# High and low parts of `act` side by side: two matmuls in place of three, with the two halves of a bank added on reading

## The chip, the core and the metric

The kernel runs on one core of a Trainium2 chip, as one launch. The metric is the device time of that launch in microseconds (us). TensorE multiplies matrices into PSUM, a memory of eight banks of 512 fp32 columns on each of 128 partitions; VectorE (DVE in the profile), ScalarE (ACT) and GpSimd (POOL) work on vectors; SyncE (SP) issues the DMAs that bring the weights. The engines run side by side and wait for each other only through semaphores.

## What is computed

Two transformer blocks of two layers each on a sequence of 256 tokens and a width of 1024, batch 1, all in fp32. The first block has token pooling with a latent attention, a neighbourhood attention, cross-attention to a memory, and MLPs with a squared ReLU. The second has SwiGLU layers (inner width 2816), a gated linear recurrence, and a dilated attention, each followed by a layer norm. Cut to the parts in which the changed projections stand (`rg_out` and `do` are the projections by `w_out` and `w_o` at the end of the recurrence and of the dilated attention):

```python
def squared_relu_mlp(h, w1, w2):
    a = jax.nn.relu(h @ w1)
    return (a * a) @ w2

def swiglu(x, w_in, w_out):
    gate, up = jnp.split(x @ w_in, 2, axis=-1)
    return (jax.nn.silu(gate) * up) @ w_out

# first block, layer i
    x = x + jnp.concatenate([a, b], axis=-1) @ w_out_e[e]     # even: out_e
    x = x + c @ w_out_o[o]                                    # odd: out_o
    x = x + memory_cross_attention(...)                       # ends in o @ w_o: mo0, mo1
    x = x + squared_relu_mlp(rms_norm(x, ff_norm_g[i]), w_ff1[i], w_ff2[i])
# second block
    x = layer_norm(ALPHA * x + 0.5 * swiglu(...), ...)        # fo00, fo01, fo10, fo11
    x = layer_norm(ALPHA * x + mix, ...)                      # rg_out, do
```

## The kernel before

**Layout.** Activations lie with features on the partitions: a tensor of width 1024 is 8 chunks of 128 partitions by 256 tokens (`S` = 256). A projection computes output chunk m as the sum over contraction chunks k of a 128 × 128 weight block by the 256 columns of input chunk k.

**High and low parts.** The matmuls take the type fp32r. To keep fp32's accuracy each operand is split in a high part and the rest, and a product is three matmuls into the same 256 columns of one bank (`three`, lines 385 to 389): weight high by input high, weight high by input low, weight low by input high. Inputs of width 1024 lie in `in_hi` and `in_lo`, the results of attention, of an MLP's or SwiGLU's first half and of the recurrence in `act_hi` and `act_lo`, two tensors of up to 22 chunks. The tuples are `ins` and `acts` (line 613).

**Weights.** `STREAM` lists the weight matrices in order of use, cut into units of 1024, 1280 or 1408 columns (8, 10 or 11 blocks of 128). SyncE loads them through a ring of four slots, ScalarE makes the high part `w_hi` (line 904), VectorE the low part `w_lo` (line 1355, `split`). A unit is split four units ahead of its use, when TensorE is done with the slot (`unit_used`).

**Projections.** `project` (lines 391 to 449) runs over output chunks m and contraction chunks k. Output chunk m goes to bank m mod 4, of which it uses the first 256 columns. For chunks past the fourth TensorE waits on `acc_free` until the bank's earlier chunk is read. A projection with up to 11 contraction chunks that must wait for its inputs one by one starts with two or three output chunks side by side (`wide`), so that it can follow the inputs. `ff2_*` and `fo*` have two units for each output chunk and 16 and 22 contraction chunks; `out_e`, `out_o`, `mo0`, `mo1` and `do` have 8, `rg_out` has 10. All have 8 output chunks.

**Reading the banks.** VectorE reads each finished chunk. In the first block `add_to_x` (line 1410) adds it to `x`, in the second `into_y` (line 1710) adds it to `y`, which holds the scaled `x`. That operation releases the bank (`acc_free`), and others wait for the same semaphore: ScalarE's `next_input` (line 925), which makes the high part of the next projection's input, GpSimd's `squares` (line 1886), which sum the squares for the norm, and in the second block GpSimd's `norm_sums` (line 1966) and ScalarE's `ln_squares` (line 1210). VectorE goes through a projection in `units` (line 1358), in program order: add of a finished chunk, split of the next weight unit, and in `out_e`, `out_o`, `mo*` and the last `ff2` of a layer the low part of the next input (`input_low`, line 1376, `in_lo`). After chunk 4 of a projection that ends in a layer norm, `into_y` also subtracts a first mean from all eight chunks (lines 1722 to 1731). `link` (line 1344) makes VectorE wait for its own operation before it issues the next.

**End of a layer norm's projection** (`into_layer_norm`, line 802). TensorE waits for GpSimd's sum of squares (`sq_sum`) and its sum of the last chunks (`rest_part`), then for the last chunk, and forms mean and variance.

**The other user of the tensors.** `rg_out` reads chunks 10 to 19 of `act`, written in pairs from the recurrence (`lru_hi`, `lru_lo`); `out_mem` hands the memory attention's results on in pairs.

## Time and profile before

| | us |
|---|---|
| runs, median (lowest to highest of 3) | 2052.57 (2046.98 to 2057.17) |
| profiled execution | 2056.56 |
| its span, first to last instruction | 2054.8 |

Mean granted TensorE clock over the span: 0.963 of full speed. A row of a timeline gives the start from the span's begin, the duration, the engine, the line of the kernel, the operation, its output and inputs with their shapes, how many of one kind are merged (x5), and in brackets how long the engine stood idle ahead of it and what released it. A matmul's duration includes the time in which its results leave the array, so successive matmuls overlap in the timeline; the distance of their starts is what each adds to the time. PE is TensorE's matmuls, PEld its weight loads.

### The profile page before, as it was taken

How to read it: one execution, taken by the hardware profiler on the slowest of the kernel's cores; microseconds unless marked ns; L12 is line 12 of the kernel's file. 1: busy time of each engine (PE TensorE's matmuls, PEld its weight loads, DVE VectorE, ACT ScalarE, POOL GpSimd, SP SyncE). 2: the span in 40 equal slices, each digit the busy share in tenths (PEclk: the TensorE clock that was granted, in tenths of full speed). 3: DMA queues.
4: the chain of work that ended last, by engine and by line, in shares of the span. 5: the costliest groups of instructions: out<-in, count | busy, mean ns of one | idle time of the engine just before them, and what ended most of it. 6: DMA issues, size and time to landing. Idle time of an engine off the chain costs nothing.

```text
span 2054.8 us, 38539 instructions
## 1 busy us (share of the span) xinstructions
PE 1944.2 (95%) x14668; PEld 1843.1 (90%) x14668; DVE 1235.4 (60%) x1737; ACT 1018.9 (50%) x1559; POOL 536.7 (26%) x508
## 2 busy tenths in 40 slices
PE   7889999999899999999998879999999999889998
PEld 6757999999559999999998779999999999679998
DVE  5746575564566655555557765555555565966554
ACT  4345554444345544455536746544455443546543
POOL 1122072540123352312213131212022120632212
PEclk9989999999879999999998989999999999989999
DMA  6402355555415355555643435563556545025562
GB/s 229 142 31 91 106 180 183 182 184 164 128 47 164 104 190 181 184 183 184 208 161 125 134 111 174 184 205 124 195 184 193 197 144 181 5 72 156 182 209 78
DMA packets 86458, 312.30 MB, mean 152 GB/s; under 512 B 10048, under 2 KB 15296, under 8 KB 86080
## 3 DMA queue, kind: packets, MB, share of 16 engines
q1 hardware_dynamic: 80928, 304.75, 45.8%
q10 hardware_dynamic: 5408, 5.84, 1.0%
q8 instruction: 87, 1.43, 0.3%
q14 instruction: 35, 0.29, 0.0%
HBM read 309.50 MB, written 1.05 MB: 151 GB/s over the span
## 4 chain that ended last, share of the span: by engine, by line
PE 84%; DVE 9%; ACT 3%; issue 2%; POOL 1%; ACTq 0%; DMA 0%; SPq 0%; DVEq 0%; POOLq 0%
PE pt L387 24%; PE pt L388 24%; PE pt L389 24%; DVE w_lo L1355 2%; PE pt L588 1%; PE pt L472 1%; PE pt L476 1%; PE pt L474 1%; PE pt L607 1%; DVE scr L1527 1%; PE pt L597 1%; DVE big L1804 1%; PE pt L725 1%; PE pt L514 1%; ACT w_hi L904 1%
## 5 line engine op out<-in xcount | busy, mean ns | idle before, releaser
L1355 DVE TENSOR_TENSOR w_lo<-raw,w_hi 128x1024 fp32r<-128x1024 f32 (+2 forms) x548 | 706.5, 1291 | 521.8 <-ACT w_hi L904 519.1
L904 ACT ACTIVATE w_hi<-raw 128x1024 fp32r<-128x1024 f32 (+2 forms) x548 | 600.2, 1098 | 760.3 <-PE pt L389 713.7
L387 PE MATMUL pt<-in_hi,w_hi 128*128 128x256 f32 x2688 | 771.0, 287 | 37.2 <-issue 15.6
L388 PE MATMUL pt<-in_lo,w_hi 128*128 128x256 f32 x2688 | 766.4, 285 | 0.0
L389 PE MATMUL pt<-in_hi,w_lo 128*128 128x256 f32 x2688 | 766.2, 285 | 0.0
L387 PEld LDWEIGHTS pt<-in_hi,w_hi 128*128 128x128 f32 x2688 | 522.3, 194 | 42.1 <-issue 35.7
L388 PEld LDWEIGHTS pt<-in_lo,w_hi 128*128 128x128 f32 x2688 | 522.2, 194 | 0.2
L389 PEld LDWEIGHTS pt<-in_hi,w_lo 128*128 128x128 f32 x2688 | 521.9, 194 | 0.0
L387 PE MATMUL pt<-act_hi,w_hi 128*128 128x256 f32 (+1 forms) x1676 | 479.8, 286 | 19.1 <-DVE big L1853 12.0
L388 PE MATMUL pt<-act_lo,w_hi 128*128 128x256 f32 (+1 forms) x1676 | 476.5, 284 | 0.0
L389 PE MATMUL pt<-act_hi,w_lo 128*128 128x256 f32 (+1 forms) x1676 | 476.5, 284 | 0.0
L387 PEld LDWEIGHTS pt<-act_hi,w_hi 128*128 128x128 f32 (+1 forms) x1676 | 323.8, 193 | 21.7 <-DVE big L1853 12.2
L388 PEld LDWEIGHTS pt<-act_lo,w_hi 128*128 128x128 f32 (+1 forms) x1676 | 323.8, 193 | 0.3
L389 PEld LDWEIGHTS pt<-act_hi,w_lo 128*128 128x128 f32 (+1 forms) x1676 | 323.6, 193 | 0.0
L1949 POOL TENSOR_TENSOR act_lo<-scr,act_hi 128x256 f32 x88 | 119.9, 1363 | 491.7 <-ACT act_hi L1261 491.7
L1897 POOL TENSOR_TENSOR y<-x 128x256 f32<-128x256 f32 x48 | 50.0, 1047 | 240.3 <-DVE x L1412 192.2
L1933 POOL TENSOR_TENSOR scr<-scr 128x256 f32<-128x256 f32 x64 | 75.3, 1177 | 136.0 <-ACT act_hi L1146 135.8
L1935 POOL TENSOR_TENSOR act_lo<-scr,act_hi 128x256 f32 x64 | 56.5, 883 | 12.6 <-POOL scr L1933 12.6
L1785 DVE SCALAR_TENSOR_TENSOR scr<-scr,pt 128x256 f32<-128x256 f32 x88 | 37.0, 421 | 30.7 <-PE pt L389 28.7
L588 PE MATMUL pt<-big 128*128 128x256 f32 (+2 forms) x160 | 51.4, 477 | 0.8 <-DVE big L1436 0.8
L904 ACT ACT_TABLE_LOAD x40 | 51.3, 1283 | 0.8
L1960 POOL TENSOR_TENSOR scr<-scr,con 128x512 f32<-128x512 f32 x16 | 17.7, 1105 | 123.8 <-DMA scr<-in_rpb 123.8
(230 smaller groups left out, 1838.4 us busy)
## 6 DMA issues: line engine op xcount, KB each, us to landing
raw<-in_fi SPq DMA_DIRECT2D x176, 512.0 KB, 3.4
raw<-in_ff SPq DMA_DIRECT2D x128, 512.0 KB, 3.4
raw<-in_fo SPq DMA_DIRECT2D x64, 704.0 KB, 4.0
raw<-in_dq SPq DMA_DIRECT2D x24, 512.0 KB, 4.3
raw<-in_mq SPq DMA_DIRECT2D x16, 512.0 KB, 4.2
raw<-in_mo SPq DMA_DIRECT2D x16, 512.0 KB, 3.5
raw<-in_rg_u SPq DMA_DIRECT2D x10, 512.0 KB, 3.4
raw<-in_rg_y SPq DMA_DIRECT2D x10, 512.0 KB, 3.3
```

The source lines that it names most:

```text
L387: nc.tensor.matmul(o, lhs_hi, rhs_hi, start=start, stop=False)
L388: nc.tensor.matmul(o, lhs_hi, rhs_lo, start=False, stop=False)
L389: return nc.tensor.matmul(o, lhs_lo, rhs_hi, start=False, stop=stop)
L472: nc.tensor.matmul(o, in_hi[:, k, ts], w_hi[:, u % RING, w], start=(k == 0), stop=False)
L588: mm = nc.tensor.matmul(pt[:, h % banks, t * S:t * S + S], q(h, n)[:, t * P:t * P + P], k(h, n), start=(n == 0), stop=(n == parts - 1))
L904: nc.scalar.activation(w_hi[:, u.slot(), w], raw[:, u.slot(), w], ACT.Copy).then_inc(hi_split, 1)
L1355: v.tensor_tensor(w_lo[:, u.slot(), w], raw[:, u.slot(), w], w_hi[:, u.slot(), w].bitcast(F32), ALU.subtract).then_inc(lo_split, 1)
L1785: v.scalar_tensor_tensor(out=act_c[p.base % 2], in0=act_b[p.base % 2], scalar=0.25, in1=pt[:, m.base % 4, 0:S], op0=ALU.mult, op1=ALU.mult ...
L1897: g_.tensor_tensor(y[:, k, :], src[:, k, :], src[:, k, :], ALU.mult).then_inc(sq_made if summed else sq_ready, 1)
L1933: g_.tensor_tensor(sq, r, r, ALU.mult).then_inc(sq_tmp, 1)
L1935: g_.tensor_tensor(act_lo[:, m(), :], sq, act_hi[:, m(), :].bitcast(F32), ALU.subtract).then_inc(act_ready, 1)
L1949: g_.tensor_tensor(act_lo[:, m(), :], act_c[j % 2], act_hi[:, m(), :].bitcast(F32), ALU.subtract).then_inc(act_ready, 1)
```

## The change

`act_hi` and `act_lo` become two views of one tensor `act_both`, in which the 256 columns of a chunk's high part and the 256 of its low part are neighbours. For the twelve projections that read `acts`, all output chunks but the last use `halves`: one 512-column matmul of the weight's high part by both, into the whole bank (high product in columns 0 to 255, low product in 256 to 511), and one 256-column matmul of the weight's low part by the input's high part into the first half. VectorE adds both halves when it reads the bank: a second add behind the first, linked, and only this second one releases the bank. The last chunk of each projection keeps the three matmuls and the single add. Where pairs of chunks of `act` were addressed as one run of 512 columns, they are now addressed as two runs of 256.

```diff
--- before.py
+++ after.py
@@ -176,8 +176,8 @@
         spare = sb("spare", [P, DC, S])
         in_hi = sb("in_hi", [P, DC, S], F32R)
         in_lo = sb("in_lo", [P, DC, S], F32R)
-        act_hi = sb("act_hi", [P, FC, S], F32R)
-        act_lo = sb("act_lo", [P, FC, S], F32R)
+        act_both = sb("act_both", [P, FC, 2, S], F32R)
+        act_hi, act_lo = act_both[:, :, 0, :], act_both[:, :, 1, :]
         big = sb("big", [P, 40, S])
         scr = sb("scr", [P, 2304])
         par = sb("par", [P, NPARAM])
@@ -388,6 +388,11 @@
                 nc.tensor.matmul(o, lhs_hi, rhs_lo, start=False, stop=False)
                 return nc.tensor.matmul(o, lhs_lo, rhs_hi, start=False, stop=stop)
 
+            def halves(b, lhs_hi, lhs_lo, both, start, stop):
+
+                nc.tensor.matmul(pt[:, b, :], lhs_hi, both.rearrange("p t s -> p (t s)"), start=start, stop=False)
+                return nc.tensor.matmul(pt[:, b, 0:S], lhs_lo, both[:, 0, :], start=False, stop=stop)
+
             def project(name, kc, src, wait_src=None, after=None, each=None, first_k=0, pending=0,
                         follows=False, wide=2):
 
@@ -395,7 +400,13 @@
                 upm = 2 if kc > 11 else 1
                 nb = 4
                 kpu = kc // upm
-                s_hi, s_lo = src
+
+                def step(m, b, hi, lo, k, start, stop):
+                    if src is acts and m < m_n - 1:
+                        return halves(b, hi, lo, act_both[:, first_k + k], start, stop)
+                    s_hi, s_lo = src
+                    return three(pt[:, b, 0:S], hi, lo, s_hi[:, first_k + k, :], s_lo[:, first_k + k, :], start, stop)
+
                 if m0 and not follows:
 
                     pe.wait_ge(acc_free, m0 - pending)
@@ -411,9 +422,7 @@
                             u = Pos(u0 + j)
                             if kq == 0:
                                 pe.wait_ge(lo_split, u(1))
-                            mm = three(pt[:, j, 0:S], w_hi[:, u.slot(), w], w_lo[:, u.slot(), w],
-                                       s_hi[:, first_k + kq, :], s_lo[:, first_k + kq, :],
-                                       kq == 0, kq == kc - 1)
+                            mm = step(0, j, w_hi[:, u.slot(), w], w_lo[:, u.slot(), w], kq, kq == 0, kq == kc - 1)
                             if kq == kc - 1:
                                 mm.then_inc(unit_used, 1)
                     if each:
@@ -428,7 +437,6 @@
                             continue
                         m = Pos(m0 + k + j, i, size)
                         b = (k + j) % nb
-                        o = pt[:, b, 0:S]
                         if k + j >= nb or follows:
 
                             pe.wait_ge(acc_free, m(1 - nb))
@@ -441,9 +449,7 @@
 
                                     pe.wait_ge(*wait_src(kq))
                                 w = slice(kk * P, kk * P + P)
-                                mm = three(o, w_hi[:, u.slot(), w], w_lo[:, u.slot(), w],
-                                           s_hi[:, first_k + kq, :], s_lo[:, first_k + kq, :],
-                                           kq == 0, kq == kc - 1)
+                                mm = step(k + j, b, w_hi[:, u.slot(), w], w_lo[:, u.slot(), w], kq, kq == 0, kq == kc - 1)
                             mm.then_inc(unit_used, 1)
                         if each and k + j > 0:
                             each(Pos(k + j - 1, i, size))
@@ -1111,7 +1117,7 @@
                 return go
 
             def out_mem(h):
-                return pt[:, 7 - 2 * (h % 2), :], chunks(act_hi, 2 * h, 2), chunks(act_lo, 2 * h, 2)
+                return pt[:, 7 - 2 * (h % 2), :].rearrange("p (n s) -> p n s", n=2), act_hi[:, 2 * h:2 * h + 2, :], act_lo[:, 2 * h:2 * h + 2, :]
 
             attend("mla", MLA_HEADS, exps_plain, 512, out_64("mla"))
             units("out_e", after=next_input("xa0"))
@@ -1307,7 +1313,7 @@
 
             def lru_hi(p):
                 act.wait_ge(lru_out, p + 1)
-                nc.scalar.activation(chunks(act_hi, RC + 2 * p, 2), chunks(big, 2 * p, 2), ACT.Copy
+                nc.scalar.activation(act_hi[:, RC + 2 * p:RC + 2 * p + 2, :], big[:, 2 * p:2 * p + 2, :], ACT.Copy
                                      ).then_inc(act_hi_ready, 1)
 
             for k in range(RC):
@@ -1409,6 +1415,8 @@
 
             def add_to_x():
                 def go(m):
+                    if m.base < DC - 1:
+                        link(v.tensor_tensor(x[:, m(), :], x[:, m(), :], pt[:, m.base % 4, S:2 * S], ALU.add))
                     v.tensor_tensor(x[:, m(), :], x[:, m(), :], pt[:, m.base % 4, 0:S], ALU.add
                                     ).then_inc(acc_free, 1)
                 return go
@@ -1647,7 +1655,7 @@
                 return go
 
             def out_mem(h):
-                return pt[:, 7 - 2 * (h % 2), :], chunks(act_hi, 2 * h, 2), chunks(act_lo, 2 * h, 2)
+                return pt[:, 7 - 2 * (h % 2), :].rearrange("p (n s) -> p n s", n=2), act_hi[:, 2 * h:2 * h + 2, :], act_lo[:, 2 * h:2 * h + 2, :]
 
             attend("mla", MLA_HEADS, maxes_plain, norms_full, out_64("mla"), first=mla_norms)
             units("out_e", before=add_to_x(), after=input_low("xa0", x))
@@ -1715,10 +1723,14 @@
                     if b == 0 and n:
                         dve.wait_ge(ln_out, DC * n)
                     if b <= FIRST_MEAN:
-                        v.scalar_tensor_tensor(out=y[:, b, :], in0=x[:, b, :], scalar=ALPHA, in1=o,
-                                               op0=ALU.mult, op1=ALU.add).then_inc(acc_free, 1)
+                        e = v.scalar_tensor_tensor(out=y[:, b, :], in0=x[:, b, :], scalar=ALPHA, in1=o,
+                                                   op0=ALU.mult, op1=ALU.add)
                     else:
-                        v.tensor_tensor(y[:, b, :], y[:, b, :], o, ALU.add).then_inc(acc_free, 1)
+                        e = v.tensor_tensor(y[:, b, :], y[:, b, :], o, ALU.add)
+                    if b < DC - 1:
+                        link(e)
+                        e = v.tensor_tensor(y[:, b, :], y[:, b, :], pt[:, b % 4, S:2 * S], ALU.add)
+                    e.then_inc(acc_free, 1)
                     if b == FIRST_MEAN:
                         dve.wait_ge(mean_ready, n + 1)
                         link(v.tensor_scalar(ln_shift, pt[:, 4, 0:S], -1.0 / (FIRST_MEAN * P), None, ALU.mult))
@@ -1937,8 +1949,8 @@
 
             def lru_lo(p):
                 pool.wait_ge(act_hi_ready, ACT0["lru"] + p + 1)
-                g_.tensor_tensor(chunks(act_lo, RC + 2 * p, 2), chunks(big, 2 * p, 2),
-                                 chunks(act_hi, RC + 2 * p, 2).bitcast(F32), ALU.subtract).then_inc(act_ready, 1)
+                g_.tensor_tensor(act_lo[:, RC + 2 * p:RC + 2 * p + 2, :], big[:, 2 * p:2 * p + 2, :],
+                                 act_hi[:, RC + 2 * p:RC + 2 * p + 2, :].bitcast(F32), ALU.subtract).then_inc(act_ready, 1)
 
             def swiglu_lo(l, f):
                 name = f"fi{l}{f}"
```

## Rows read from the trace of the kernel before

**Rows 1.** Page, part 1: busy us (share of the span) and instructions by engine.

```profile
PE 1944.2 (95%) x14668; PEld 1843.1 (90%) x14668; DVE 1235.4 (60%) x1737; ACT 1018.9 (50%) x1559; POOL 536.7 (26%) x508
```

**Rows 2.** Groups by line and shape, TensorE: count, busy us, mean ns, idle.

```profile
L387 PE MATMUL pt<-act_hi,w_hi 128*128 128x256 f32 x1660 | 475.1, 286 | 19.1 <-DVE big L1853 12.0 <-DVEq L1811 5.0 <-DVEq L1817 2.2
...
L387 PEld LDWEIGHTS pt<-act_hi,w_hi 128*128 128x128 f32 x1660 | 321.2, 194 | 21.7 <-DVE big L1853 12.2 <-issue 7.9 <-DVEq L1817 1.3
```

**Rows 3.** Timeline of TensorE in `mo1`: start us, duration us, engine, line, operation.

```profile
700.04 0.28 PE L387 MATMUL pt<-act_hi,w_hi 128*128 128x256 f32 x1
...
703.64 0.28 PE L387 MATMUL pt<-in_hi,w_hi 128*128 128x256 f32 x1
```

**Rows 4.** Table of stretches, in `ff1_00` to `ff1_01`.

```profile
core 0: us, PE busy (x) PEld busy (x) DVE busy (x) ACT busy (x) POOL busy (x), PEclk, DMA share, GB/s
300.00:400.00 100.00, 100.00 (x835) 100.00 (x835) 54.92 (x63) 43.27 (x55) 40.72 (x40) 1.00 0.57 186
```

**Rows 5.** Timeline of TensorE in `mem_v`, 512 columns.

```profile
44.17 0.39 PE L472 MATMUL pt<-w_hi,in_hi 128*128 128x512 f32 x1
...
48.70 0.39 PE L476 MATMUL pt<-w_lo,in_hi 128*128 128x512 f32 x1
```

**Rows 6.** Timeline of TensorE, ahead of and behind `kv_v` (512 columns).

```profile
1452.83 0.28 PE L389 MATMUL pt<-in_hi,w_lo 128*128 128x256 f32 x1
1452.94 0.40 PE L472 MATMUL pt<-w_hi,in_hi 128*128 128x512 f32 x1
...
1474.51 0.39 PE L476 MATMUL pt<-w_lo,in_hi 128*128 128x512 f32 x1
1474.73 0.28 PE L387 MATMUL pt<-in_hi,w_hi 128*128 128x256 f32 x1
1474.85 0.28 PE L388 MATMUL pt<-in_lo,w_hi 128*128 128x256 f32 x1
```

**Rows 7.** Groups by line and shape, VectorE: the add into `x`.

```profile
L1412 DVE TENSOR_TENSOR x<-x,pt 128x256 f32<-128x256 f32 x64 | 26.6, 415 | 33.6 <-PE pt L389 33.6
```

**Rows 8.** Timeline of VectorE in `rg_u`: three linked operations of one convolution.

```profile
1098.71 1.51 DVE L1804 SCALAR_TENSOR_TENSOR big<-pt,par,big 128x255 f32<-128x255 f32 x3
```

**Rows 9.** Timeline of VectorE in `ff2_00`.

```profile
343.81 0.42 DVE L1412 TENSOR_TENSOR x<-x,pt 128x256 f32<-128x256 f32 x1 [0.50 <-PE pt L389]
344.96 1.23 DVE L1355 TENSOR_TENSOR w_lo<-raw,w_hi 128x1024 fp32r<-128x1024 f32 x1 [0.73 <-ACT w_hi L904]
```

**Rows 10.** Timeline of VectorE in `out_e`.

```profile
191.10 0.41 DVE L1412 TENSOR_TENSOR x<-x,pt 128x256 f32<-128x256 f32 x1
...
193.33 0.41 DVE L1412 TENSOR_TENSOR x<-x,pt 128x256 f32<-128x256 f32 x1
...
201.44 1.52 DVE L1355 TENSOR_TENSOR w_lo<-raw,w_hi 128x1024 fp32r<-128x1024 f32 x1 [0.40 <-ACT w_hi L904]
...
206.75 0.41 DVE L1412 TENSOR_TENSOR x<-x,pt 128x256 f32<-128x256 f32 x1
...
208.34 0.83 DVE L1383 SCALAR_TENSOR_TENSOR in_lo<-x,par,in_hi 128x256 fp32r<-128x256 f32 x1
```

**Rows 11.** Timeline of TensorE in `mq0`, the first matmul of contraction chunk 7.

```profile
210.89 0.28 PE L387 MATMUL pt<-in_hi,w_hi 128*128 128x256 f32 x1
```

**Rows 12.** Timelines of VectorE, GpSimd and TensorE at the end of `do`.

```profile
1831.37 0.42 DVE L1718 SCALAR_TENSOR_TENSOR y<-x,pt 128x256 f32<-128x256 f32 x1
...
1838.41 0.41 DVE L1721 TENSOR_TENSOR y<-y,pt 128x256 f32<-128x256 f32 x1
...
1838.97 1.58 POOL L1986 TENSOR_TENSOR scr<-y 128x256 f32<-128x256 f32 x1 [2.02 <-DVE y L1721]
...
1843.62 0.61 PE L791 MATMUL pt<-con,spare 128*128 128x1 f32 x4 [3.23 <-POOL spare L1979]
```

**Rows 13.** Timeline of TensorE at the end of `rg_out`.

```profile
1223.78 0.60 PE L791 MATMUL pt<-con,spare 128*128 128x1 f32 x4 [1.10 <-POOL spare L1979]
```

## The prediction

> **What bounds the kernel now.** I read the page's busy times first: TensorE's matmuls cover 95% of the span, the next engine 60% [rows 1]. Busy time is no proof of a bound, because a matmul record is longer than the step from one matmul to the next: the 256-column matmuls on `act` last 286 ns each and there are 1660 of each of the three kinds [rows 2]. So I read the timeline for the step. At the end of `mo1` thirty matmuls of 256 columns start within 3.60 us (from 700.04 to 703.64), 0.1200 us apart, with nothing between them [rows 3]. The table of stretches says the same for a long stage: 835 matmuls in 100 us at a granted clock of 1.00, which is 0.1198 us each [rows 4]. In these stages time is the number of matmuls times their step; neither DMA nor a split of the weights ends a wait there.
>
> **What a matmul costs beyond its columns.** The granted clock of 1.00 is 2.4 GHz, at which 256 columns are 0.1067 us and 512 are 0.2133 us. In `mem_v`, 512-column matmuls of the same number type start 0.2265 us apart (44.17 to 48.70 is 20 steps) [rows 5]. So 256 columns cost 0.1200 and 512 cost 0.2265: both carry about 13 ns on top of the columns. One 512-column matmul in place of two of 256 saves 2 × 0.1200 − 0.2265 = 0.0135 us, one such fixed part. Is this also true where sizes alternate, as the change makes them? No row shows a long alternation, but the two kinds of seam are there: the step from a 256 to the first 512 is 0.11 us, and from the last 512 to the first 256 is 0.22, then 0.12 to the next [rows 6]. Each step is that of the matmul which goes first, so I take 0.2265 + 0.1200 for the new pair against 0.3600 for the old three.
>
> **How many pairs.** The new form runs for the chunks 0 to 6 of the twelve projections that read `act`: four `ff2` with 16 contraction chunks, four `fo` with 22, `out_e`, `out_o`, `mo0`, `mo1` and `do` with 8, `rg_out` with 10. That is 7 × (64 + 88 + 40 + 10) = 1414 pairs, so 1414 matmuls and as many weight loads less. With all of it on the path the change is worth 1414 × 0.0135 = 19.1 us.
>
> **What is added.** VectorE gets a second add for 84 chunks, and a wait on its own first add ahead of it. An add of this form takes 415 ns [rows 7]. The wait is bounded by the linked triple of the convolution, three operations in 1.51 us, 0.50 us each with their waits [rows 8]. So 0.42 to 0.50 us per add, some 37 us in all; I take 0.42, since the linked operations there are longer ones themselves. What is queued behind the waiting add on VectorE is the next split of a weight unit, the low part of the next input, and the accumulator's release, which moves to the second add and is what ScalarE's `in_hi`, GpSimd's squares and sums, and the matmuls four chunks on wait for. The last chunk has one add as before, so no projection's end gets an add of its own.
>
> **`ff2` and `fo`.** In `ff2` an add at 343.81 is followed by 0.73 us of idleness until ScalarE has the next weights, and only then by the split at 344.96 [rows 9]. The second add lies in this hole. A chunk lasts 5.76 us here and 7.92 in `fo` (16 and 22 times 0.36), and the accumulators have three chunks of slack. Cost: nothing. If the hole were gone, 0.42 us would still have to eat a split's lead of several units before TensorE sees it. The last chunk, which gives the earlier chunks' sums and squares 5.8 to 7.9 us to finish, is unchanged. So these 7 × (64 + 88) = 1064 pairs bring their whole 1064 × 0.0135 = 14.4 us.
>
> **The four projections with 8 chunks whose result goes into `x`** (`out_e`, `out_o`, `mo0`, `mo1`; I read `out_e`, `mo0` has the same pattern). Here VectorE also makes `in_lo`, and nearly fills the time: its adds start 2.23 us apart from the first to the second (191.10, 193.33), while TensorE's chunk is 2.88 and becomes 2.77. From the add of chunk 1 at 191.10 to that of chunk 7 at 206.75 it has only a little idleness (the 0.40 before the split at 201.44 is the largest) [rows 10]. Six more adds are 2.5 us; less the idleness (about 0.7) and the earlier chunk ends (0.2 to 0.7), chunk 7's add comes 1.2 to 1.6 us later than now, and with it the last `in_lo`, now from 208.34 to 209.17 (0.83 us) [rows 10]: 210.3 to 210.8. TensorE now wants it at 210.89 [rows 11], and with 7 × 8 × 0.0135 = 0.76 us won would want it at 210.13. A slack of 1.7 us turns into a wait of 0.2 to 0.7 us. I take 0.4: each of the four brings 0.76 − 0.4, together 1.4 us. Bounds: 3.0 (no wait) to about 0.
>
> **`do` and `rg_out`.** Their end isn't set by matmuls. In `do` TensorE waits 3.23 us for GpSimd's sum before it goes on at 1843.62; the chain to it starts at VectorE's add of chunk 5 (1838.41), from which GpSimd's first step at 1838.97 (1.58 us) is released; that add comes late, since chunk 4's at 1831.37 is followed by the recentring of all eight chunks [rows 12]. Chunk 4 ends 5 × 8 × 0.0135 = 0.54 us earlier, but its second add and chunk 5's follow: −0.54 + 0.42 + 0.42 = +0.3. GpSimd's last steps may also run beside a split that is now later (its steps take 0.72 or about 1.6 us): +0.3 to +1.2; I take a loss of 0.5. In `rg_out` the same chain ends a wait of 1.10 us at 1223.78 [rows 13]: −5 × 10 × 0.0135 + 0.84 = +0.2 and up to 0.9 more; I take a loss of 0.3. So the 126 pairs there bring nothing.
>
> **Sum.** 14.4 + 1.4 − 0.5 − 0.3 = 15.0 us, 0.73%. The profiled execution took 2056.56 us (span 2054.8), so it would take 2041.6. It is 4 us above the median of the runs, 2052.57; against that I forecast **2037.6 us**.
>
> **A rule that speaks against it.** The steps are 0.1200 and 0.2265 us [rows 3, 5]. The Trainium skill, "TensorE: Matmul & The Clock Gate", section "Back-to-back issue gap", puts the gap at columns over 2.4 GHz plus 2.5 ns. By it a removed matmul would be worth only 2.5 ns, an estimate of 3.5 us for 1414. This trace has some 13 ns at both widths and disagrees.
> GpSimd's step of 1.58 us in `do` [rows 12] lies partly beside a split. The Trainium skill, "SBUF — State Buffer", section "Who interferes with whom", says that a VectorE instruction with two inputs from SBUF contends with a GpSimd one that reads there, and one with a single SBUF input doesn't. The new add has one of its inputs in PSUM; by this it would delay GpSimd only by what it pushes back.
>
> **Rivals.**
> A. *The fixed part stays:* most of the 13 ns belongs to the change of weights or to the columns and the wide matmul in the pair takes nearly two steps of 256, say 0.237 of the 0.240. Then 1064 × 0.0025 = 2.7 us are won and 0.8 lost again in `do` and `rg_out`: about 2051 us, no change. For it: no row shows alternation over a longer stretch. Against it: both widths [rows 3, 5], and both seams [rows 6].
> B. *VectorE becomes the bound of the six short projections:* the added add and its wait cost 0.5 us, and the backlog goes on into the next stage. At 1 us lost on each of the six, 14.4 − 6 = 8 us are left: 2044 us, within 0.5%. For it: the cadence above [rows 10]. Against it: the slack of 1.7 us at the seam [rows 10, 11], and that the stages behind (`mq`, `ff1`) have no `in_lo` to make.
> C. *All of it arrives:* 19.1 us, 2033.5 us. It needs the GpSimd chain in `do` and `rg_out` to get shorter, which the sum above excludes; it counts to the forecast's range.
> D. *Slower:* the load of the next weights lasts 194 ns [rows 2] and is hidden today behind equal steps. If after a 256-column matmul that follows a 512 one the load shows by more than 13.5 ns, the pair loses. Were it all that exceeds the step, 0.194 − 0.120 = 0.074 us, the 1414 pairs would cost 1414 × (0.074 − 0.0135) = 86 us: 2138 us. Against it: the 256-column step right after the last 512 is 0.12 [rows 6].
>
> **How the numbers follow.** The forecast with C has 0.74, B 0.15, A 0.06, D 0.05. About 0.5% is what a measurement of this kernel can tell from no change, that is 10.3 us: the forecast is faster, A and B are the same, D is slower: 0.74, 0.21, 0.05. Range: at the low end the full 19.1 and the spread of the runs downward (2052.57 − 2046.98 = 5.6): 2028. At the high end B with the spread upward (4.6): 2048. A lies just outside and D far out, together 0.11.
>
> **What would show it.** Right: the wide matmul 0.2265 us ahead of the next one, 0.3465 per pair, and 13254 matmuls instead of 14668; `ff2` 1.5 us shorter each and `fo` 2.1; in `ff2` the split after the two adds still released by ScalarE; in `do` the wait for GpSimd about 4.5 us instead of 3.23; at the seam of `out_e` a first wait on `in_lo` of under 1 us. Wrong: a pair of 0.355 us or more (A, D), new idleness of TensorE on splits or `acc_free` inside `ff2` or `fo`, a seam wait over 1 us (B), or a granted clock below 1.00 in these stages.

## The result, and the profile after

The changed kernel takes 2047.42 us (median of 20 runs, 2041.16 to 2051.62), the kernel before 2053.74 beside it (20 runs, 2046.98 to 2060.11): a ratio of 0.9969, 95% interval 0.9960 to 0.9977. It is faster by 6.3 us; 15.0 were forecast. The span of its profiled execution is 2044.8 us. The stages below are read in one profiled execution of each kernel.

Part 1 of the page of the changed kernel:

```profile
PE 1930.2 (94%) x13254; PEld 1766.3 (86%) x13254; DVE 1276.2 (62%) x1835; ACT 1017.6 (50%) x1559; POOL 533.3 (26%) x508
```

The 1414 matmuls are gone, and VectorE has 40.8 us more to do [rows 1]. The groups by line and shape show the pair (L393, L394) and the two reads of an accumulator (L1419, L1420 into `x`; L1732 into `y`); columns as in [rows 2]:

```profile
L393 PE MATMUL pt<-act_both,w_hi 128*128 128x512 f32 x1414 | 503.3, 401 | 12.0 <-DVE big L1865 12.0
...
L394 PE MATMUL pt<-act_both,w_lo 128*128 128x256 f32 x1414 | 398.0, 281 | 0.0
...
L1420 DVE TENSOR_TENSOR x<-x,pt 128x256 f32<-128x256 f32 x64 | 26.9, 420 | 3.9 <-PE pt L389 2.0
L1419 DVE TENSOR_TENSOR x<-x,pt 128x256 f32<-128x256 f32 x56 | 23.3, 416 | 29.6 <-PE pt L394 29.6
```

The reads cost the 0.42 us that were taken for them, and no new idleness stands at the pair. The step does not show in these means, so here is the timeline of TensorE in `ff2_00` (start, duration, engine, line, operation), to be set against the steps of [rows 3]:

```profile
346.27 0.40 PE L393 MATMUL pt<-act_both,w_hi 128*128 128x512 f32 x1
346.51 0.28 PE L394 MATMUL pt<-act_both,w_lo 128*128 128x256 f32 x1
346.63 0.40 PE L393 MATMUL pt<-act_both,w_hi 128*128 128x512 f32 x1
...
348.39 0.40 PE L393 MATMUL pt<-act_both,w_hi 128*128 128x512 f32 x1
```

From 346.27 to 348.39 there are six pairs in 2.12 us, 0.3533 each, where 0.3465 was forecast and three matmuls took 0.3600. (The expectations below put this pair at 353.5 ns.) The table of stretches, over chunks of `ff2_01`, excludes the clock (columns as in [rows 4]):

```profile
412.00:452.00 40.00, 40.00 (x230) 34.77 (x229) 29.13 (x34) 17.83 (x22) 14.58 (x15) 1.00 0.58 185
```

The other loss is in `do`. Lines of the lists of TensorE's waits (total us, times, longest), first of before, then of the changed kernel:

```profile
PE pt L791 <- POOL spare L1979: 4.3, 2, 3.2
```

```profile
PE pt L797 <- POOL spare L1991: 5.6, 2, 3.9
...
PE pt L813 <- POOL scr L1984: 0.9, 1, 0.9
```

L791 and L797 are the same line, a sum behind `do` and `rg_out` that needs GpSimd's squares; L813 is the matmul of the first mean inside `do`, which did not wait before.

By stage, from the timelines (first matmul of a stage to its last; for `rg_out` and `do` on to the next stage's first), in us:

| stage | before | after | won | forecast |
|---|---|---|---|---|
| `ff2`, each of four | 45.96 | 45.21 | 0.75 | 1.5 |
| `fo`, each of four | 63.66 | 62.35 | 1.31 | 2.1 |
| `out_e`, `out_o` | 23.02 | 22.65 | 0.37 | 0.36 |
| `mo0`, `mo1` | 23.10 | 22.35 | 0.75 | 0.36 |
| `rg_out` | 39.50 | 39.96 | −0.46 | −0.3 |
| `do` | 35.67 | 37.84 | −2.17 | −0.5 |
| `fi11`, behind `do` | 128.10 | 129.04 | −0.94 | 0 |

Together 3.0 + 5.2 + 0.7 + 1.5 − 0.5 − 2.2 − 0.9 = 6.8 us, against 6.3 between the medians. `ff2` and `fo` gave 8.2 of 14.4, `do` took 3.1 with the stage behind it instead of 0.5.

### The profile page after: what moved, and what is told of

Same layout as the page of the kernel before. It is cut to its first block, busy times and chain, and to the rows that moved or that the text cites. A ratio compares the mean times of both kernels' runs of the same rounds, so it can differ in the third digit from the quotient of the medians.

```text
span 2044.8 us, 35889 instructions
## 1 busy us (share of the span) xinstructions
PE 1930.2 (94%) x13254; PEld 1766.3 (86%) x13254; DVE 1276.2 (62%) x1835; ACT 1017.6 (50%) x1559; POOL 533.3 (26%) x508
## 4 chain that ended last, share of the span: by engine, by line
PE 83%; DVE 9%; ACT 4%; issue 3%; ACTq 1%; POOL 1%; DMA 0%; SPq 0%; DVEq 0%; POOLq 0%
PE pt L387 16%; PE pt L388 16%; PE pt L389 16%; PE pt L393 16%; PE pt L394 8%; DVE w_lo L1361 2%; PE pt L478 1%; PE pt L482 1%; PE pt L480 1%; ACTq L1205 1%; DVE scr L1535 1%; PE pt L594 1%; DVE big L1816 1%; ACT w_hi L910 1%; PE pt L731 1%
## 5 line engine op out<-in xcount | busy, mean ns | idle before, releaser
L393 PE MATMUL pt<-act_both,w_hi 128*128 128x512 f32 x1414 | 503.3, 401 | 12.0 <-DVE big L1865 12.0
L394 PE MATMUL pt<-act_both,w_lo 128*128 128x256 f32 x1414 | 398.0, 281 | 0.0
L393 PEld LDWEIGHTS pt<-act_both,w_hi 128*128 128x128 f32 x1414 | 267.7, 189 | 77.9 <-DVE big L1865 12.2
L394 PEld LDWEIGHTS pt<-act_both,w_lo 128*128 128x128 f32 x1414 | 269.1, 190 | 0.2
L1961 POOL TENSOR_TENSOR act_both<-scr,act_both 128x256 f32 x88 | 116.2, 1320 | 496.7 <-ACT act_both L1267 496.7
L1909 POOL TENSOR_TENSOR y<-x 128x256 f32<-128x256 f32 x48 | 56.2, 1176 | 242.3 <-DVE x L1420 193.9
L387 PE MATMUL pt<-act_both,w_hi 128*128 128x256 f32 (+1 forms) x262 | 76.4, 292 | 7.0 <-DVEq L1823 4.9
L388 PE MATMUL pt<-act_both,w_hi 128*128 128x256 f32 (+1 forms) x262 | 75.3, 287 | 0.0
L389 PE MATMUL pt<-act_both,w_lo 128*128 128x256 f32 (+1 forms) x262 | 75.2, 287 | 0.0
L1947 POOL TENSOR_TENSOR act_both<-scr,act_both 128x256 f32 x64 | 55.8, 872 | 15.9 <-POOL scr L1945 15.9
L387 PEld LDWEIGHTS pt<-act_both,w_hi 128*128 128x128 f32 (+1 forms) x262 | 50.8, 194 | 8.7 <-issue 6.6
```

What stands on the lines that cost most here:

```text
L387: nc.tensor.matmul(o, lhs_hi, rhs_hi, start=start, stop=False)
L388: nc.tensor.matmul(o, lhs_hi, rhs_lo, start=False, stop=False)
L389: return nc.tensor.matmul(o, lhs_lo, rhs_hi, start=False, stop=stop)
L393: nc.tensor.matmul(pt[:, b, :], lhs_hi, both.rearrange("p t s -> p (t s)"), start=start, stop=False)
L394: return nc.tensor.matmul(pt[:, b, 0:S], lhs_lo, both[:, 0, :], start=False, stop=stop)
L1909: g_.tensor_tensor(y[:, k, :], src[:, k, :], src[:, k, :], ALU.mult).then_inc(sq_made if summed else sq_ready, 1)
```

## The experiments

Two questions: why does a pair take 0.3533 us in `ff2`, and what does `do` pay for? Beside each time of several runs stands its ratio to the kernel before, measured beside it; the changed kernel's is 0.9969, and 0.001 is 2.1 us. Diffs are against the changed kernel.

**The reads without the wide matmul** (`e1_adds_alone`).

```diff
-                nc.tensor.matmul(pt[:, b, :], lhs_hi, both.rearrange("p t s -> p (t s)"), start=start, stop=False)
+                if start:
+                    ...
+                else:
+                    nc.tensor.matmul(pt[:, b, 0:S], lhs_hi, both[:, 0, :], start=False, stop=False)
+                    nc.tensor.matmul(pt[:, b, S:2 * S], lhs_hi, both[:, 1, :], start=False, stop=False)
```

> The new layout of act and the second adds, but the wide matmul only for the first contraction chunk of an output chunk (84 of them); the others are again three matmuls of 256 columns, the second one into the upper half of the bank. So 84 pairs can win and 1330 can't. Theory (the missing gain is in TensorE's pair, VectorE's adds are hidden but in the six short projections): ff2 and fo within 0.2 us of their length before (45.96 and 63.66 us), total 1 to 3 us above the kernel before. Rival (the adds take the gain): total 6 to 10 us above the kernel before.

Measured: 2058.12 us, ratio 1.0018 (1.0005 to 1.0031), 3.7 us slower. `ff2` 45.91 and `fo` 63.60 are as before, so the reads are hidden there; `do` takes 38.10, `rg_out` 40.64, `fi11` 129.05: 2.4 + 1.1 + 1.0 us more than before. The price is above the 1 to 3 us of the theory and below the rival's 6. The stages that lost are those where GpSimd sums behind the reads, and `fi10` behind `rg_out`: 129.38 us in this trace, 128.17 before and 128.11 in the changed kernel.

**The pair without the reads** (`e2_no_second_add`).

```diff
-                    if m.base < DC - 1:
-                        link(v.tensor_tensor(x[:, m(), :], x[:, m(), :], pt[:, m.base % 4, S:2 * S], ALU.add))
...
-                    if b < DC - 1:
-                        link(e)
-                        e = v.tensor_tensor(y[:, b, :], y[:, b, :], pt[:, b % 4, S:2 * S], ALU.add)
```

> The changed kernel without the second adds: the upper half of the banks isn't read, so the products of the weights' high parts with act's low parts are left out. Theory (TensorE's pair): pairs in ff2 keep their 353.5 ns, ff2 and fo as long as in the changed kernel (45.2 and 62.35), total 1 to 3 us below it. Rival (the adds): total 8 to 10 us below the changed kernel.

Measured: 2042.27 us, ratio 0.9936 (0.9921 to 0.9950). `ff2` and `fo` stay at 45.21 and 62.35 to the hundredth: nothing that VectorE does sets the pair there. `do` falls to 35.19, `rg_out` to 38.96, `fi11` to 128.15: 2.7 + 1.0 + 0.9 us less than in the changed kernel. By the ratios the whole is some 6.8 us below it, between the 1 to 3 us of the theory and the rival's 8 to 10, and with their intervals 3 to 10: the stages decide here, and these three account for 4.6.

**The other half of the bank** (`e3_upper_half`). The narrow matmul writes 256 columns that the wide one ahead of it has just written too; here these are the upper 256 of the bank and not the lower.

```diff
-                return nc.tensor.matmul(pt[:, b, 0:S], lhs_lo, both[:, 0, :], start=False, stop=stop)
+                return nc.tensor.matmul(pt[:, b, S:2 * S], lhs_lo, both[:, 0, :], start=False, stop=stop)
```

> The narrow matmul goes into the upper half of the bank instead of the lower; the sum of the halves is the same. Theory (the rhythm of wide and narrow): pairs and total as in the changed kernel, 353 ns in ff2, within 2 us. Rival (the narrow matmul meets the half that the wide one has just written): pairs of 347 ns everywhere, ff2 44.5 us, total 7 to 9 us below the changed kernel.

Measured: 2049.62 us, ratio 0.9973 (0.9963 to 0.9983), `ff2` 45.21, `fo` 62.35: no change. Which half is written again plays no part.

**All wide matmuls of a unit, then all narrow ones** (`e4_grouped`).

```diff
+                                for kk in range(kpu):
+                                    ...
+                                    nc.tensor.matmul(pt[:, b, :], w_hi[:, u.slot(), kk * P:kk * P + P], both, start=kq == 0, stop=False)
+                                for kk in range(kpu):
+                                    ...
+                                    mm = nc.tensor.matmul(pt[:, b, 0:S], w_lo[:, u.slot(), kk * P:kk * P + P], act_hi[:, first_k + kq, :],
```

> In each weight unit all wide matmuls first (8, 10 or 11), then all narrow ones; the first two chunks of a short projection stay in turns. Theory (what is lost comes from wide and narrow in turns): inside a group wide steps fall to 226.7 ns after some eight, narrow ones are 120, a pair is 347 to 351 on average; ff2 44.6 to 45.0 us, fo 61.7 to 62.0, total 3 to 6 us below the changed kernel. Rival (a wide matmul on act costs 236 by its operand, high and low as neighbours): wide steps stay at 233 to 241 through each group, ff2 45.2 or longer, total as the changed kernel.

Measured: 2040.98 us, ratio 0.9928 (0.9911 to 0.9945). TensorE in `ff2_00`, eight matmuls to a row:

```profile
342.00 2.00 PE L452 MATMUL pt<-act_both,w_hi 128*128 128x512 f32 x8
343.84 1.11 PE L455 MATMUL pt<-act_both,w_lo 128*128 128x256 f32 x8
344.80 0.40 PE L452 MATMUL pt<-act_both,w_hi 128*128 128x512 f32 x1
```

Eight wide ones take 1.84 us, 0.230 each, and eight narrow ones 0.96, 0.120 each: 0.350 a pair, and each `ff2` is at 44.75, each `fo` at 61.90. That is 0.46 and 0.45 us less than in the changed kernel, 3.6 us for the eight; the ratios differ by some 8 us, where 3 to 6 were expected, and their intervals allow 4 to 12. Steady wide matmuls of `mem_v` took 0.2265 [rows 5], so a run of eight pays some 0.03 us for its beginning. That was there to be read in the kernel before, at the seam from `kv_k` to `kv_v`, right behind the two rows that I had read in [rows 6]:

```profile
1453.18 0.40 PE L474 MATMUL pt<-w_hi,in_lo 128*128 128x512 f32 x1
...
1454.11 0.39 PE L476 MATMUL pt<-w_lo,in_hi 128*128 128x512 f32 x1
1454.33 0.39 PE L472 MATMUL pt<-w_hi,in_hi 128*128 128x512 f32 x1
```

From 1452.94 [rows 6] to 1454.11 are five steps in 1.17 us; by the unrounded starts of the trace they are 233, 236, 229, 232 and 231 ns, 0.232 us on average, and only the next is 0.227.

**One fp32 matmul ahead** (`e5_fp32_ahead`). The timeline of the changed kernel in `fo00` shows two rhythms of one and the same code, on either side of the fp32 matmul L813:

```profile
1040.39 0.40 PE L393 MATMUL pt<-act_both,w_hi 128*128 128x512 f32 x1
...
1045.69 0.40 PE L393 MATMUL pt<-act_both,w_hi 128*128 128x512 f32 x1
...
1046.40 0.60 PE L813 MATMUL pt<-scr,con 128*128 128x256 f32 x2
1046.65 0.58 PE L393 MATMUL pt<-act_both,w_hi 128*128 128x512 f32 x1
...
1047.53 0.39 PE L393 MATMUL pt<-act_both,w_hi 128*128 128x512 f32 x1
...
1052.73 0.40 PE L393 MATMUL pt<-act_both,w_hi 128*128 128x512 f32 x1
```

Ahead of L813 fifteen pairs take 5.30 us, behind it 5.20. Over all of chunks 0 to 4 of every `fo` it is 353.3 ns a pair, and 346.7 behind L813, once the first pairs are past. So, with one more such matmul ahead:

```diff
+                if src is acts and upm == 2:
+                    nc.tensor.matmul(pt[:, 5, 0:S], ones, con[:, CCOL["ident"]:CCOL["ident"] + S], start=True, stop=True)
```

> The changed kernel with one more fp32 matmul (128x256, two passes, into a free bank) ahead of each ff2 and fo. Theory (pairs in turns keep one of two rhythms, 353.5 or 346.7 ns, and an fp32 matmul between can move them from one to the other, as the one behind chunk 4 of fo does): ff2's pairs come to 346.7 and ff2 to 44.5 us plus the new matmul's 0.3 to 0.5; in fo the first chunks come to 346.7 and what follows the fp32 matmul behind chunk 4 may fall back to 353.5. Rival (the rhythm belongs to the projection and its data): ff2 stays at 353.5 and 45.2 us plus 0.3 to 0.5.

Measured: one run of 2041.52 us (span 2039.7); what counts here are the stages. TensorE at the start of `ff2_01`:

```profile
408.29 0.60 PE L434 MATMUL pt<-con 128*128 128x256 f32 x2
408.54 0.58 PE L393 MATMUL pt<-act_both,w_hi 128*128 128x512 f32 x1
...
409.07 0.40 PE L393 MATMUL pt<-act_both,w_hi 128*128 128x512 f32 x1
...
414.27 0.39 PE L393 MATMUL pt<-act_both,w_hi 128*128 128x512 f32 x1
```

From 409.07 to 414.27 fifteen pairs take 5.20 us. All four `ff2` are at 44.64 and all four `fo` at 61.80, with pairs of 346.7 ns from the second unit of weights (8 or 11 pairs) to the end of chunk 6, also behind L813. The new matmul costs 0.25 us ahead of each. The same instructions with the same operands can run at the forecast step or 7 ns above it.

**A narrow matmul of 128 columns** (`e6_narrow_128`) and **half a load ahead of the wide one** (`e7_half_load`).

```diff
-                return nc.tensor.matmul(pt[:, b, 0:S], lhs_lo, both[:, 0, :], start=False, stop=stop)
+                return nc.tensor.matmul(pt[:, b, 0:P], lhs_lo, both[:, 0, 0:P], start=False, stop=stop)
```

> The narrow matmul of the pair takes 128 columns instead of 256 (the products of the weights' low parts with the other 128 tokens are left out). If a step is the matmul's columns plus 13 ns: narrow steps of 67 ns, pairs 53 ns shorter, ff2 about 39.2 us. Rival (behind a narrow matmul the load of the next weights sets the step, whatever the columns): pairs of 340 ns or more, ff2 above 43.5 us.

```diff
-                nc.tensor.matmul(pt[:, b, :], lhs_hi, both.rearrange("p t s -> p (t s)"), start=start, stop=False)
+                if start:
+                    ...
+                else:
+                    nc.tensor.matmul(pt[0:64, b, :], lhs_hi[:, 0:64], both.rearrange("p t s -> p (t s)"), start=False, stop=False)
```

> The wide matmul loads 64 weight columns instead of 128 for all contraction chunks but the first (the products of the other 64 output features' high parts are left out). It is the load that lies behind the narrow matmul. Theory (that load is what the wide matmul waits for in the slow rhythm): ff2's pairs at 346.7 ns or less, ff2 44.5 us or less. Rival (the size of the load has no part in it): pairs of 353.5 ns, ff2 45.2 us.

Measured: one run each, 2022.6 and 2030.06 us. TensorE in `ff2_00`, of the first:

```profile
346.20 0.22 PE L394 MATMUL pt<-act_both,w_lo 128*128 128x128 f32 x1
346.26 0.44 PE L393 MATMUL pt<-act_both,w_hi 128*128 128x512 f32 x1
346.55 0.22 PE L394 MATMUL pt<-act_both,w_lo 128*128 128x128 f32 x1
...
346.88 0.22 PE L394 MATMUL pt<-act_both,w_lo 128*128 128x128 f32 x1
```

and of the second:

```profile
346.31 0.39 PE L396 MATMUL pt<-act_both,w_hi 128*64 128x512 f32 x1
346.54 0.28 PE L397 MATMUL pt<-act_both,w_lo 128*128 128x256 f32 x1
...
347.33 0.39 PE L396 MATMUL pt<-act_both,w_hi 128*64 128x512 f32 x1
```

Both come to 0.340 us a pair (0.68 for two; 1.02 for three); `ff2` is 43.73 and 43.81, as the rival of the first and the theory of the second had it. Half the columns of the narrow matmul bring 13 ns and not 53: the wide one starts 0.06 us behind the narrow one, but then takes up to 0.29 until the next. Take away 0.2265 and some 0.113 are left between the start of a narrow matmul and the time from which the wide one runs at its own pace. With half the load, and the narrow matmul at its full 256 columns, the 13 ns are gone as well: the wide one runs at 0.227 at once, 0.113 behind the start of the narrow one. So the load that follows the narrow matmul is part of what a pair pays, as far as single runs show it: the halved wide matmul also writes half the partitions, and in chunks 0 to 4 of `do` its pairs still took 346.6 ns. The Trainium skill, "TensorE: Matmul & The Clock Gate", section "LDWEIGHTS (loading the stationary operand)", gives a load its columns over 1.2 in ns, 107 for 128 columns. The records of the loads agree with that rate but not with that length: they last 189 ns for 128 columns and 135 for 64 (`e7_half_load`), 0.84 ns a column and some 80 beside. Why equal pairs then settle at 353.3 in one place and at 346.7 in another is not shown by this.

**There and back, with `rg_out` and `do` as before** (`e8_back_and_ln_short`): wide first in the first unit of a chunk, narrow first in the second, which halves the changes of width.

```diff
+                                if h == 0:
+                                    wides()
+                                    mm = narrows()
+                                else:
+                                    narrows()
+                                    mm = wides()
...
+                with_wide = name not in ("rg_out", "do")
...
-                    if b < DC - 1:
+                    if b < DC - 1 and n not in (1, 4):
```

> Wide matmuls of a unit first, then the narrow ones, and in the second unit of an output chunk the other way round, so that in ff2 and fo a wide run follows a narrow one once per chunk; rg_out and do are left as before, with three matmuls and one add. Theory (a change from narrow to wide costs some 20 ns, and the adds in do cost its end and the seam behind it about 3 us): ff2 44.6 us, fo 61.75, do with its gap 35.7 instead of 37.8 and fi11 128.1 instead of 129.0; 14 to 17 us below the kernel before, 8 to 10 below the changed one. Rival (what do loses comes from the new layout of act and not from the adds): do with its gap stays at 37 us or more.

Measured: 2038.51 us, ratio 0.9928 (0.9914 to 0.9941); `ff2` 45.15 to 45.22 instead of 44.6, `fo` 61.83, `do` 35.61, `rg_out` 39.57. The time is 14.8 us below the kernel before, within the expected 14 to 17, though each `ff2` missed by 0.6 us: that agreement is in part luck. In `ff2` the order brings a wait of its own: the narrow matmuls of chunk 0 go through `act` at 0.12 us a chunk and catch up with GpSimd, which counts a chunk ready only with its low part. One step there is 0.60 us instead of 0.12. From the list of TensorE's waits:

```profile
PE pt L464 <- POOL act_both L1974: 1.2, 4, 0.3
```

`do` and `rg_out` are back at 35.67 and 39.50 of before within 0.1 us, with the new layout of `act` in place. The layout is not what they pay for.

**`rg_out` and `do` alone** (`e10_ln_short_alone`): the changed kernel with the last two edits of `e8_back_and_ln_short`.

> The changed kernel, with only rg_out and do left as before (three matmuls of 256 columns, one read). My account of the two traces gives back 0.4 us at rg_out and 3.1 us at do and the stage behind it: do 24.0 + 11.6 us, rg_out 31.5 + 8.0 as before, every other act stage as in the changed kernel (ff2 45.21, fo 62.35), and the time 3.5 us below it, about 2044 at a ratio of 0.995 to before. Rival, that do lost its time to the layout of act_lo and act_hi in one tensor and not to the second read: do stays at 24.9 + 12.9 and the time within 1 us of the changed kernel's ratio, 0.997.

Measured: 2044.12 us, ratio 0.9940 (0.9922 to 0.9957). `do` 35.61, `rg_out` 39.60, `fi11` 128.53: 2.2 + 0.4 + 0.5 = 3.1 us less than in the changed kernel, `ff2` and `fo` unchanged, `mo0` and `mo1` 0.38 longer each. The wait for GpSimd is that of before to the tenth:

```profile
PE pt L799 <- POOL spare L1993: 4.3, 2, 3.2
```

**With the fp32 matmul** (`e9_fp32_ln_short`: `e10_ln_short_alone` and the edit of `e5_fp32_ahead`) and **with the grouping** (`e11_grouped_ln_short`: `e4_grouped` and the last two edits of `e8_back_and_ln_short`).

> rg_out and do as before, and one fp32 matmul of 128x256 ahead of each ff2 and fo, whose result nobody reads. Theory, that the matmul ahead decides in which of the two rhythms the pairs run and that each effect adds to the other: ff2 44.64, fo 61.80, rg_out 31.5 + 8.0, do 24.0 + 11.6; against the kernel with rg_out and do alone 4 x 0.57 + 4 x 0.55 = 4.5 us less, of which the fp32 matmuls take back about 8 x 0.25 = 2.0: 2041 to 2042, ratio 0.994. If the pairs fall back to 353.5 ns, the fp32 matmuls only cost, and it is 2 us above the kernel without them.

> All the 512-column matmuls of a unit of weights ahead of all its 256-column ones, and rg_out and do as before. ff2 44.75 and fo 61.90 as where the grouping stood alone (ratio 0.9928), do and rg_out as before: 3.5 us below that, ratio 0.991, about 2036. If the two gains overlap (the stage behind do waits for its weights either way), it stays at 0.9925 and above.

Measured: 2036.86 us, ratio 0.9905 (0.9889 to 0.9921), and 2038.66 us, ratio 0.9918 (0.9899 to 0.9937). The stages are as expected, the time of the first is not: 0.994 and 2041 to 2042 us were expected, outside its interval, and of the 7.3 us between its median and that of `e10_ln_short_alone` the stages account for 2.5. `ff2` is 44.64 and `fo` 61.80 in the first, 44.75 and 61.90 in the second, `do` 35.65 in both. Both beat the kernel before and the changed one; their intervals overlap, so which of the two is better stays open. Against `e4_grouped` the second isn't told apart by its time either (0.9928, overlapping); `do`, `rg_out` and `fi11` are 2.2 + 0.3 + 0.5 us shorter in it.

## Why the prediction was wrong in its size

*Bound and direction: right.* The time also lies in the stated range, at its upper end, but that end was set by rival B, whose mechanism did not come about: luck. Time in `ff2` and `fo` is the number of matmuls times their step, at a granted clock of 1.00, with no wait on splits or `acc_free`. The reads are hidden there (`e1_adds_alone`, `e2_no_second_add`).

*The step that failed first: "I take 0.2265 + 0.1200 for the new pair".* The saving per pair, 0.0135 us, was mis-sized. It is 0.75 us / 112 pairs = 0.0067 in `ff2` and 1.31 / 154 = 0.0085 in `fo`, because the pairs run at 353.3 ns there, save for those behind L813. The argument was that each step is that of the matmul which goes first; it rested on one 256 ahead of a 512 and one behind [rows 6], in rows rounded to 10 ns, while the term itself was 13.5 (the 0.12 read from 1474.73 to 1474.85 is 113 ns unrounded). But the 0.2265 was the step of a long run in `mem_v` [rows 5], and in the change every wide matmul stands behind a narrow one. The nearer row was the begin of the run in [rows 6]: five steps of 0.232. With them a pair would have been 0.352, the saving 0.008 and the gain of the 1064 pairs 8.3 us; measured 8.2, though part of that agreement is luck, as `fo` mixes two rhythms. The forecast pair exists (`mo0`, `mo1`, behind L813, after `e5_fp32_ahead`), so 0.3465 was a value that the chip can reach and not the one to count on.

*The four short projections: the sum nearly right, its two terms not.* The forecast was 0.76 won and 0.4 given back to a wait on the last `in_lo`. There is no such wait: TensorE goes from `out_e` to `mq0` within its 0.12 us. The delay on VectorE was priced too high: counted from the projection's first matmul, chunk 7's last add starts 0.6 us later than before, and not 1.2 to 1.6. VectorE's last lines in `out_e`, changed kernel:

```profile
208.40 0.41 DVE L1420 TENSOR_TENSOR x<-x,pt 128x256 f32<-128x256 f32 x1
208.73 1.43 DVE L1361 TENSOR_TENSOR w_lo<-raw,w_hi 128x1024 fp32r<-128x1024 f32 x1
210.08 0.83 DVE L1389 SCALAR_TENSOR_TENSOR in_lo<-x,par,in_hi 128x256 fp32r<-128x256 f32 x1
```

`in_lo` is done at 210.91. `mq0` starts at 206.54 here and at 205.85 before, where its contraction chunk 7 began at 210.89 [rows 11]; so it is wanted at 211.58. Of the slack of 1.7 us 0.67 is left. `out_e` and `out_o` won 0.37 because their pairs are at 353.3 ns, `mo0` and `mo1` 0.75 at 346.7. The 1.4 us that were forecast became 2.2.

*The second step that failed: "I take a loss of 0.5" in `do`.* The chain at the end was the right one; the mean ahead of it was left out, and the clock behind it was put at nothing. VectorE, GpSimd and TensorE in `do`, timelines of the changed kernel:

```profile
1818.25 0.42 DVE L1732 TENSOR_TENSOR y<-y,pt 128x256 f32<-128x256 f32 x1
...
1818.75 1.65 POOL L1984 TENSOR_TENSOR scr<-scr,y 128x256 f32<-128x256 f32 x1 [0.27 <-DVE y L1732]
...
1820.17 0.42 DVE L1732 TENSOR_TENSOR y<-y,pt 128x256 f32<-128x256 f32 x1
1820.45 0.70 PE L813 MATMUL pt<-scr,con 128*128 128x256 f32 x2 [0.93 <-POOL scr L1984]
1821.18 0.42 DVE L1736 TENSOR_SCALAR scr<-pt 128x256 f32<-128x256 f32 x1 [0.59 <-PE pt L813]
...
1828.23 0.42 DVE L1732 TENSOR_TENSOR y<-y,pt 128x256 f32<-128x256 f32 x1
1828.79 1.57 POOL L1998 TENSOR_TENSOR scr<-y 128x256 f32<-128x256 f32 x1 [2.47 <-DVE y L1732]
...
1833.45 0.61 PE L797 MATMUL pt<-con,spare 128*128 128x1 f32 x4 [3.88 <-POOL spare L1991]
1833.92 0.99 PE L797 MATMUL pt<-con,scr 128*128 128x1 f32 x4
```

and of the kernel before, beside [rows 12]:

```profile
1831.81 0.42 DVE L1724 TENSOR_SCALAR scr<-pt 128x256 f32<-128x256 f32 x1
...
1844.09 0.58 PE L791 MATMUL pt<-con,scr 128*128 128x1 f32 x4
```

The sum counted chunk 4 0.54 us earlier, its second read, and that of chunk 5. Only the last was sized right: from the recentring (L1724, L1736) to the end of the wait it is 11.81 us before and 12.27 after, 0.46 more. From there on GpSimd has four steps without a pause in both kernels (4.60 and 4.61 us), so the second reads of later chunks cost nothing there. The recentring itself starts 1.11 us later, counted from the first matmul of `do` (1816.09 before, 1804.35 after), where the sum had 0.12 earlier. Chunk 4's matmuls end only 0.08 us earlier: the low level of the clock covers more of the first pairs (steps of 0.427 and 0.213 us for the first 2.3 us of `do`, before of 0.213 for the first 1.4). And GpSimd starts the fourth chunk's share of the mean only behind that chunk's second read: so L813, which had not waited, waits 0.93 us, and VectorE, done with chunk 4, waits 0.59 for L813.

Another 0.6 us of `do` and the 0.9 of `fi11` are the granted clock. Tables of stretches, before and after (columns as in [rows 4]):

```profile
1845.00:1855.00 10.00, 7.56 (x33) 7.00 (x34) 7.12 (x20) 4.82 (x10) 3.65 (x5) 0.50 0.04 14
```

```profile
1834.00:1847.00 13.00, 10.56 (x47) 10.00 (x47) 8.68 (x24) 6.10 (x14) 3.65 (x5) 0.50 0.09 35
```

At 0.50, the level of 1.2 GHz, the small sums of L791 and L797 start 0.21 us apart and not 0.11, and the 256-column matmuls 0.213 and not 0.120. Before, the clock fell at 1844.8, 1.2 us behind the wait of 3.23 us, and rose at 1855.0; after, it fell at 1833.9, already 0.45 us behind the wait of 3.88, and rose at 1847.6: 13.7 us in place of 10.2. The sums behind the wait took 0.61 us more by it, and `fi11` began with 25 slow matmuls and not 15, 0.93 us more. So `do` lost 1.11 + 0.46 + 0.61 = 2.2 us. The low stretch lasted 13.6 or 13.7 us in all seven profiles with the second reads in `do`, 10.2 or 10.3 in the five that leave `do` with single reads and three matmuls, and 6.9 in two parts in `e2_no_second_add`. That the clock fell earlier because the wait was longer is argued from this, not shown.

In `e10_ln_short_alone` the wait is 3.24 us again; 1.15 of the 2.2 us that `do` won back lie ahead of its end, the rest, and the 0.5 of `fi11`, go with the shorter stretch at 0.50. `do`'s share is 2.7 of the 3.1 us that this run won back; 0.4 are `rg_out`'s, for which 0.3 were forecast.

*The rivals.* D fell: the load is part of what a pair pays, but all that a pair takes beyond 0.340 is 7 to 13 ns, not 74. A was nearer than its chance: the 7.7 ns won per pair on average (8.2 us over 1064) lie about halfway between the forecast's 13.5 and its 2.5, which by its own steps, 0.240 less 0.237, should read 3. C fell with the step of the pair. B's end of the time came about (0.31% is within 0.5%), but not by its mechanism: the second reads set the end in `do` and `rg_out` alone, not in the four with `in_lo`. By the Trainium skill, "TensorE: Matmul & The Clock Gate", section "Back-to-back issue gap", weighed ahead of the result, an estimated 2.5 ns would have been won per pair; `ff2` shows 6.7 and `fo` 8.5, between it and the forecast.

*What stays open.* What decides between the two rhythms is not shown. Behind an fp32 matmul all `ff2` and `fo` ran at 346.7 ns, in `e5_fp32_ahead` and in `e9_fp32_ln_short`; in `rg_out` of the changed kernel L813 turned the pairs the other way, from 346.7 to 353; and `mo0` ran at 346.7 in the changed kernel and at 353.3 in `e10_ln_short_alone`, with the same code up to there. By the unrounded starts the slow rhythm repeats after three pairs (361, 349, 350 ns) and the fast one after two (350, 343), and the pair times seen, 340.0, 346.7 and 353.3, lie some 6.7 ns apart. Open too is what sets the moment at which the clock falls.

## What to carry to other kernels

A matmul's step read in a long run of its own size is not its step in a mixed run: take the step from the first few matmuls behind a change of size, read several of them and not one, and keep the difference as the bound. Where two sizes alternate, try them grouped, each unit's wide ones ahead of its narrow ones; here that took 0.46 us from each `ff2` and 0.45 from each `fo` against the alternation, 3.6 us in all. A read that is free in a stage bound by matmuls is not free where a chain of sums across VectorE and GpSimd sets the end: there, leave the accumulator in one piece. And look at the granted clock behind such a wait: here it cost 1.5 us, about as much as the later end of the wait.

## What the runs showed of the hardware that was not expected

Pairs of 512 and 256 columns run in one of two steady rhythms, 346.7 or 353.3 ns, with equal instructions, operands and granted clock, and keep it over 96 pairs and more; one fp32 matmul of 0.25 us between can turn them from one to the other. Behind a change from 256 to 512 columns five matmuls started 0.232 us apart on average before the 0.2265 of a long run was reached. A narrow matmul of 128 columns between wide ones still took 0.113 us of its pair, with a full load of 128 columns behind it (one run; smaller ones were not tried). And with the second reads in `do` the granted clock stood at 0.50 for 13.7 us behind it instead of 10.2.
